# Forgetting attention taken head by head from PSUM, with the causal mask and the gates added by matmul

## The chip, the cores and the metric

One core of a Trainium2 chip runs the whole program. The metric is device time in microseconds (us) for one execution, as the median of several runs; lower is better.

## What is computed

Two blocks of a hybrid network on 256 tokens of width 1024, in fp32. The first has a mixer (a recurrent unit, gated linear attention, softmax attention) and a feed-forward layer. The second has a convolution layer, a feed-forward layer, *forgetting attention* and a last feed-forward layer. The change lies in the forgetting attention alone:

```python
def forgetting_attention(h, w_q, k, v, log_fcum, w_o):
    q = (h @ w_q).reshape(bsz, s, N_HEADS, HEAD_DIM).transpose(0, 2, 1, 3) * (HEAD_DIM ** -0.5)
    for i in range(s // Q_BLOCK):                      # two blocks of 128 queries
        logits = jnp.einsum("bhqd,bhkd->bhqk", qb, kb)
        logits = logits + log_fcum[:, :, q0:kend, None] - log_fcum[:, :, None, :kend]
        logits = jnp.where(kpos[None, :] <= qpos[:, None], logits, -jnp.inf)
        p = jax.nn.softmax(logits, axis=-1)
        outs.append(jnp.einsum("bhqk,bhkd->bhqd", p, vb))
    return o @ w_o
```

There are 16 heads of 64; `log_fcum` is the running sum of log sigmoid(h w_f + b_f) per head. The first query block sees 128 keys and the second 256, so a head has 128 x 128 and 128 x 256 logits, 384 columns in all.

## The kernel before

Every weight arrives as a *slot* of 128 x 2048 fp32 (1 MB). SP issues its load (`load`, L319) once the slot that held its landing place has been split; ScalarE rounds it to a high part (`high`, L730); VectorE subtracts for the low part (`low`, L1109); TensorE multiplies high by high and low by high. During the attention only two landing places are in use, since keys, queries and values are kept in the others. The order of work on each engine is written out by hand, engine by engine, with semaphores between.

TensorE's units in the attention: `f_slot` (a 256-column projection, 32 matmuls, L358 to L361), `t_half` (one weight slot of the output projection for one block of 128 tokens, 12 matmuls, L389), `fox_scores(g)` (four heads), `turn_probs` (12 transposes, L434), `weigh` (probabilities by values, L442 and L443). The 16 heads are four groups `g` of four. Each group shares PSUM banks 4 to 7, one bank a head, and bank 4 also takes the result of `weigh`. The scores of a head (`scores_of`, L427) are preceded by two matmuls of 16 rows (L659) that spread minus the running gate sum over all queries, once for its rounded high part and once for the rest.

VectorE then adds the query's own gate sum (`f_cols`, a transposed copy) and the causal mask while it moves the logits to SBUF (`fox_logits`, L1575), takes all maxima of the group at once (L1223), negates them, waits for ScalarE's eight exponentials (`exps`, L785), and divides (`divide`, L1230 and L1233). ScalarE copies the turned probabilities back (L794). Head 0 of the next group needs bank 4, and so waits until the result before it has been split (`weighed_low`, L1239).

Between these, VectorE works off eight `ada_step`s (L1157): each multiplies 1 MB of modulation weights, loaded by GpSimd's queue (`ada_load`, L1669) into a single place, so that a load is issued only after the step before it. The last two give the columns without which the next layer's `fold` and `ln_sum` (L1191) can't start. The recorded order of projections is k0, q0, k1, q1, k2, k3, q2, q3, then the output slots fo0 to fo3, then `gate2.0`, the first slot of the last feed-forward layer. On SP, the loads from `up2.0` on wait for the last group's scores.

Of the kernel before, what the change touches and what calls it, by code (L numbers as in the profile page):

```python
# [9 lines left out]
F32 = mybir.dt.float32  # L10
F32R = mybir.dt.float32r
# [30 lines left out]
        "zf", "k0", "q0", "k1", "q1", "k2", "k3", "q2", "q3"]  # L42
# [69 lines left out]
def weight_slots(t):  # L112
# [31 lines left out]
    for name in ("k0", "q0", "k1", "q1", "k2", "k3", "q2", "q3"):  # L144
        fox.append((name, f_source(t["w_k_2"] if name[0] == "k" else t["attn_w_q_2"][0], int(name[1]) * COLS)))
# [32 lines left out]
N_MASKS = 4 * P + 4  # L178


class Core:


    def __init__(self, nc, t):
# [60 lines left out]
        self.causal = view(work, 7 * D, 384)  # L245
# [57 lines left out]


# [4 lines left out]
def sync_program(c):  # L309
# [35 lines left out]
def tensor_program(c):  # L345
# [301 lines left out]
    pe.wait_ge(sig("fox_cum"), 1)
    for tb in range(NT):
        last = pe.transpose(ps[:, 4, tb * 16:tb * 16 + 16], c.ff[:, tb * P:(tb + 1) * P], c.ident[0:16, 0:16])
    last.then_inc(sig("f_turned"), 1)  # L650

    def fox_scores(g):
        for j in HEAD_ORDER:
            if j == 0 and g == 0:
                pe.wait_ge(sig("f_cols_ok"), 1)
            elif j == 0:
                pe.wait_ge(sig("split_lo"), SPLIT[f"fox{g - 1}"])
            for n in range(2):
                pe.matmul(ps[:, 4 + j, 0:P + S], c.pick[:, 4 * g + j:4 * g + j + 1].to_broadcast([16, P]), c.minus_f[n],  # L659
                          start=(n == 0), stop=False, skip_group_check=True)  # L660
            scores_of(j, head(c.qT[g], j), head(c.kT, 4 * g + j), False)
# [23 lines left out]
    weigh(c.fprobs_t, c.vN, 4, 3)
    pe.wait_ge(sig("probs_t"), 4)
# [5 lines left out]
    pe.wait_ge(sig("probs_t"), 5)  # L692
    fox_scores(3)
# [20 lines left out]
def scalar_program(c):  # L714
# [1157 lines left out]
```

## Time and profile before

| what | value |
|---|---|
| median of 3 runs | 1042.45 us (1038.97 to 1044.65) |
| the profiled execution | 1043.41 us, span 1042.1 us |
| TensorE busy, weight loads | 940.2 us (90%), 796.4 us (76%) |
| VectorE busy | 766.8 us (74%) |
| ScalarE busy | 488.7 us (47%) |
| mean granted TensorE clock | 0.939 of full speed |
| attention, from its first projection `zf` to `gate2.0` | about 685.65 to 840.65 us of the span |

A number such as L359 is a line of the kernel. The span runs from the first to the last instruction; the time of an execution is a little longer. A clock of 1.00 is 2.4 GHz, 0.50 is 1.2 GHz; a mean between them says how a stretch is divided between the two.

### The profile page before, as it was taken

Reading aid. Unit: us, or ns where it says so; the run is one execution under the profiler, and the core shown is the slowest. Engines: PE = TensorE matmul, PEld = TensorE weight load, DVE = VectorE, ACT = ScalarE, POOL = GpSimd, SP = SyncE. Lnnn points to the kernel's source line nnn. Section 1 sums busy time; section 2 is a strip of 40 time slices with the busy share of each in tenths; the row PEclk is TensorE's granted clock in tenths of the full one; section 3 lists DMA queues with packets and bytes.
Section 4 is the critical chain, followed back from the end, with each engine's and each line's share of the span. In section 5 each row is a group of like instructions: output and inputs, shape, how many; then the busy total and the mean of one; then the engine's idle time right before and its main releaser. Section 6 shows DMA issues by size and latency. Waiting matters only on the chain. (4 is left out here: it accounts for less than half of the span.)

```text
span 1042.1 us, 12587 instructions
## 1 busy us (share of the span) xinstructions
PE 940.2 (90%) x5018; PEld 796.4 (76%) x5018; DVE 766.8 (74%) x978; ACT 488.7 (47%) x633; POOL 80.0 (8%) x148
## 2 busy tenths in 40 slices
PE   3988867999999999988999999979987689999996
PEld 3877646888888888868888888767765478888885
DVE  5576685788787789975899878866766568756555
ACT  4465544544444555444544445655323365444451
POOL 1000512000000010010000000110000010000000
PEclk8989878999999999998999999998877799999999
DMA  8636344799898688646999993363543756766621
GB/s 287 202 115 210 121 141 137 283 325 316 308 325 221 226 295 272 229 141 208 328 327 320 317 326 122 88 223 117 202 162 115 248 180 230 209 210 214 211 100 41
DMA packets 128202, 225.43 MB, mean 216 GB/s; under 512 B 4864, under 2 KB 105360, under 8 KB 120848
## 3 DMA queue, kind: packets, MB, share of 16 engines
q1 hardware_dynamic: 117184, 156.31, 45.8%
q0 software_dynamic: 10496, 67.65, 17.9%
q8 instruction: 40, 0.66, 0.3%
q10 hardware_dynamic: 464, 0.66, 0.2%
q14 instruction: 18, 0.15, 0.1%
HBM read 223.54 MB, written 1.06 MB: 216 GB/s over the span
## 5 line engine op out<-in xcount | busy, mean ns | idle before, releaser
L1109 DVE TENSOR_TENSOR lo<-landing,hi 128x2048 fp32r<-128x2048 f32 x148 | 336.4, 2287 | 58.9 <-ACT hi L730 58.8
L359 PE MATMUL ps<-xs_a,hi 128*128 128x512 f32 x952 | 334.5, 400 | 9.2 <-DVE lo L1109 6.5
L730 ACT ACTIVATE hi<-landing 128x2048 fp32r<-128x2048 f32 x148 | 279.4, 1906 | 29.4 <-DMA landing<-in_w_in 15.6
L358 PE MATMUL ps<-xs_a,lo 128*128 128x256 f32 x833 | 234.0, 281 | 0.0
L359 PEld LDWEIGHTS ps<-xs_a,hi 128*128 128x128 f32 x952 | 174.4, 190 | 45.1 <-issue 7.4
L358 PEld LDWEIGHTS ps<-xs_a,lo 128*128 128x128 f32 x833 | 158.6, 190 | 5.4
L389 PE MATMUL ps<-hi,xs_b 128*128 128x512 f32 x480 | 139.1, 404 | 14.4 <-DVE xs_b L1239 5.0
L1157 DVE SCALAR_TENSOR_TENSOR landing<-landing,work 128x1024 f32<-128x1024 f32 x112 | 132.4, 1219 | 24.7 <-DMA landing<-in_ada 24.7
L359 PE MATMUL ps<-xs_b,hi 128*128 128x512 f32 x368 | 132.0, 406 | 4.5 <-DVE work L1147 3.1
L389 PEld LDWEIGHTS ps<-hi,xs_b 128*128 128x128 f32 x480 | 92.8, 195 | 35.6 <-issue 6.2
L389 PE MATMUL ps<-hi,xs_a 128*128 128x512 f32 x304 | 89.2, 408 | 8.8 <-DVE xs_a L1239 6.9
L358 PE MATMUL ps<-xs_b,lo 128*128 128x256 f32 x322 | 91.8, 285 | 0.0
L359 PEld LDWEIGHTS ps<-xs_b,hi 128*128 128x128 f32 x368 | 69.0, 194 | 19.7 <-DVE work L1147 3.4
L834 ACT ACTIVATE half<-ps 128x512 f32<-128x512 f32 x33 | 19.6, 594 | 124.4 <-PE ps L359 115.3
L389 PEld LDWEIGHTS ps<-hi,xs_a 128*128 128x128 f32 x304 | 59.4, 198 | 23.7 <-DVE xs_a L1239 7.1
L389 PE MATMUL ps<-lo,xs_b 128*128 128x512 f32 x240 | 76.5, 401 | 0.0
L375 PE MATMUL ps<-xs_a,hi 128*128 128x256 f32 x304 | 63.3, 311 | 7.8 <-DVE xs_a L1131 6.6
L1669 POOL DMA_DIRECT2D landing<-in_ada x56 | 29.9, 534 | 502.3 <-DVE landing L1157 502.2
L358 PEld LDWEIGHTS ps<-xs_b,lo 128*128 128x128 f32 x322 | 62.7, 195 | 2.2
L1271 DVE TENSOR_TENSOR work<-ps,half 128x512 f32<-128x512 f32 x33 | 22.8, 691 | 55.4 <-ACT half L834 55.3
L375 PEld LDWEIGHTS ps<-xs_a,hi 128*128 128x128 f32 x304 | 53.3, 214 | 10.5 <-issue 7.0
L389 PEld LDWEIGHTS ps<-lo,xs_b 128*128 128x128 f32 x240 | 46.8, 195 | 10.2
(243 smaller groups left out, 1069.0 us busy)
## 6 DMA issues: line engine op xcount, KB each, us to landing
landing<-in_ada POOLq DMA_DIRECT2D x56, 1024.0 KB, 5.3
landing<-in_ffn_w_gate SPq DMA_DIRECT2D x22, 1024.0 KB, 6.1
landing<-in_ffn_w_up SPq DMA_DIRECT2D x22, 1024.0 KB, 6.6
landing<-in_ffn_w_down SPq DMA_DIRECT2D x22, 1024.0 KB, 5.7
landing<-in_w_in SPq DMA_DIRECT2D x12, 1024.0 KB, 5.6
landing<-in_conv_w_in SPq DMA_DIRECT2D x12, 1024.0 KB, 6.4
landing<-in_w_ffn_gate SPq DMA_DIRECT2D x11, 1024.0 KB, 6.6
landing<-in_w_ffn_up SPq DMA_DIRECT2D x11, 1024.0 KB, 7.0
```

The costliest lines, as they stand in the source:

```text
L358: pe.matmul(out[:, 0:S], lo[:, h, w], xs[:, k, 0, :], start=False, stop=False)
L359: last = pe.matmul(out, hi[:, h, w], xs[:, k, :, :].rearrange("p a n -> p (a n)"), start=(k == 0), stop=(k == KB - 1))
L375: pe.matmul(out[:, :, tok], hi[:, h, w], xs[:, k, :, tok], start=(tb == 0 and k == 0), stop=False, skip_group_check=True)
L389: last = pe.matmul(ps[:, base + 2 * tb + side, :], xs[:, k0 + k, xpart, tok], w, start=first and k == 0 and xpart == 0 and wpart is hi, st ...
L730: act.activation(c.hi[:, n % NHL, :], c.raw[:, place, :], ACT.Copy).then_inc(sig("w_hi"), 1)
L834: act.activation(half[:, 0, :, :], ps[:, bank:bank + 2, S:2 * S], ACT.Copy).then_inc(sig("gate_low"), 1)
L1109: dve.tensor_tensor(c.lo[:, h, :], c.raw[:, place, :], c.hi[:, h, :].bitcast(F32), ALU.subtract).then_inc(sig("w_lo"), 1)
L1157: dve.scalar_tensor_tensor(w, w, 1.0, c.c_row, ALU.mult, ALU.mult, accum_out=total[:, 2 * part + b:2 * part + b + 1]).then_inc(sig("ada_mu ...
L1271: dve.tensor_tensor(c.gg[:, 0, :, :], ps[:, bank:bank + 2, 0:S], half[:, 0, :, :], ALU.add).then_inc(sig("gate_sum"), 1)
L1669: pool.dma_start(c.ada_raw[:, place, :].rearrange("p (k n) -> p k n", k=2), t["ada"][q].rearrange("p (k n) -> p k n", k=2)).then_inc(sig(f ...
```

## The change

- The query's own gate sum is no longer added (it is the same for a whole row, so the softmax is not changed by it): the transposed copy `f_cols` and its wait are gone.
- The two 16-row matmuls become one: `minus_f` is now one 128-row tile, zero but for the high part in rows 0 to 15 and the rest in rows 32 to 47, and `pick` has a 1 in both.
- The causal mask comes from a bf16 matmul of an identity by a 128 x 128 mask, written to the two diagonal pieces of the bank at once.
- The logits stay in PSUM. VectorE takes the maxima of one head from PSUM and negates them (`fox_max`), ScalarE takes the exponentials of that head from PSUM (`fox_exps`), VectorE divides that head (`fox_divide`). `weigh` waits for the copy of each head by itself.
- The factor 1/8 of the queries goes into the copy of the low half and into the sum (`q_sum`); four separate scalings go.
- The orders of TensorE, ScalarE and VectorE in the attention are rewritten; q1 comes before k1; the eight `ada_step`s are spread, the first one earlier; the second token half of fo0 is moved behind fo3's first half; `low(gate2.0)` now stands behind `ln_sum`, and `high(gate2.0)` behind `ln_squares`.
- SP waits, ahead of `up2.0`, for the last `weigh` too.
- Some small tiles are laid out anew (`masks`, `small`, `norm_cols`), which moves no instruction.

```diff
-    for name in ("k0", "q0", "k1", "q1", "k2", "k3", "q2", "q3"):
+    for name in FOX_BANK:
+FOX_BANK = {"k0": 2, "q0": 0, "q1": 2, "k1": 0, "k2": 2, "k3": 0, "q2": 2, "q3": 0}
...
     sp.wait_ge(sig("scores"), 4 * len(MOBA_G + FOX_G))
+    sp.wait_ge(sig("weighed"), len(MOBA_G + FOX_G))
...
+    def fox_scores(g):
+        for n, j in enumerate(HEAD_ORDER):
+            if g:
+                pe.wait_ge(sig("fox_copied"), 4 * g)
+            if g and j == 0:
+                pe.wait_ge(sig("split_lo"), SPLIT[f"fox{g - 1}"])
+            bank = ps[:, 4 + j, :]
+            pe.matmul(bank[:, 0:P + S], c.pick[:, 4 * g + j:4 * g + j + 1].to_broadcast([P, P]), c.minus_f[:, :],
+                      start=True, stop=False, skip_group_check=True)
+            pe.matmul(bank.rearrange("p (a n) -> p a n", a=2)[:, :, 0:P], c.ident16[:, :], c.mask16[:, None, :].to_broadcast([P, 2, P]),
+                      start=False, stop=False, skip_group_check=True)
+            scores_of(j, head(c.qT[g], j), head(c.kT, 4 * g + j), False)
...
     fox_scores(0)
-    f_slot("q1", 0, xs_b)
-    f_slot("k2", 2, xs_a)
-    turn_probs(c.fprobs, 2)
-    f_slot("k3", 0, xs_a)
-    weigh(c.fprobs_t, c.vN, 0, 2)
+    f_slot("k1", FOX_BANK["k1"], xs_a)
+    f_slot("k2", FOX_BANK["k2"], xs_a)
+    fox_turn(0)
+    fox_weigh(0)
+    f_slot("k3", FOX_BANK["k3"], xs_a)
     fox_scores(1)
-    f_slot("q2", 2, xs_b)
-    f_slot("q3", 0, xs_b)
-    turn_probs(c.fprobs, 3)
-    weigh(c.fprobs_t, c.vN, 4, 3)
+    f_slot("q2", FOX_BANK["q2"], xs_b)
+    fox_turn(1)
+    fox_weigh(1)
     fox_scores(2)
-    t_slot("fo0", 0, xs_a, 0, True)
-    t_half("fo1", 0, xs_a, 2, 0, False, False)
-    turn_probs(c.fprobs, 4)
-    weigh(c.fprobs_t, c.vN, 8, 4)
+    f_slot("q3", FOX_BANK["q3"], xs_b)
+    fox_turn(2)
+    fox_weigh(2)
     fox_scores(3)
+    t_half("fo0", 0, xs_a, 0, 0, True, False)
+    t_half("fo1", 0, xs_a, 2, 0, False, False)
+    fox_turn(3)
+    fox_weigh(3)
     t_half("fo2", 0, xs_a, 4, 0, False, False)
-    turn_probs(c.fprobs, 5)
-    weigh(c.fprobs_t, c.vN, 12, 5)
     t_half("fo3", 0, xs_a, 6, 0, False, True)
+    t_half("fo0", 0, xs_a, 0, 1, True, False)
...
+    def fox_max(g):
+        neg = c.soft[:, 0:8]
+        for n, j in enumerate(HEAD_ORDER):
+            dve.wait_ge(sig("scores"), 4 * FOX_G[g] + n + 1)
+            for tb, (block, width) in enumerate(QUERY_BLOCKS):
+                made = dve.tensor_reduce(neg[:, 2 * j + tb:2 * j + tb + 1], ps[:, 4 + j, block:block + width], AX.X, ALU.max)
+            step(made)
+            dve.tensor_scalar(neg[:, 2 * j:2 * j + 2], neg[:, 2 * j:2 * j + 2], -1.0, None, ALU.mult).then_inc(sig("fox_neg"), 1)
+
+    def fox_divide(g):
+        total = c.soft[:, 8:16]
+        for n, j in enumerate(HEAD_ORDER):
+            dve.wait_ge(sig("fox_exps"), 4 * g + n + 1)
+            step(dve.reciprocal(total[:, 2 * j:2 * j + 2], total[:, 2 * j:2 * j + 2]))
+            for tb, (block, width) in enumerate(QUERY_BLOCKS):
+                probs = c.fprobs[:, j, block:block + width]
+                made = dve.tensor_scalar(probs, probs, total[:, 2 * j + tb:2 * j + tb + 1], None, ALU.mult)
+            made.then_inc(sig("fox_probs"), 1)
...
     residual(1, 0)
-    residual(1, 1)
-    low(at["k1"])
     f_sum16("zf", 0, c.zf)
...
     low(at["fo0"])
-    f_sum("q2", 2, c.qT[2])
-    scale_query(2)
-    ada_step(q + 2)
+    weighed_low(c.xs_a, 2, "fox1")
+    fox_max(2)
+    fox_divide(2)
+    ada_step(q + 4)
     low(at["fo1"])
...
+    ln_sum(2, 0, 6, "fo3")
+    low(at["gate2.0"])
     ln_scale(2, 0, 13)
```

VectorE, between the third and the fourth group's softmax, before (L1233 divides, L1109 is `low`, L1157 the two halves of an `ada_step`, L1239 `weighed_low`, L1575 the first logits of the fourth group):

```order
L1233 TENSOR_SCALAR work<-work,soft 128x256
L1109 TENSOR_TENSOR lo<-landing,hi 128x2048 [waits w_hi] x2
L1157 SCALAR_TENSOR_TENSOR landing,ada_cols<-landing,work 128x1024 [waits ada_landed1]
L1157 SCALAR_TENSOR_TENSOR landing,ada_cols<-landing,work 128x1024
L1157 SCALAR_TENSOR_TENSOR landing,ada_cols<-landing,work 128x1024 [waits ada_landed1]
L1157 SCALAR_TENSOR_TENSOR landing,ada_cols<-landing,work 128x1024
L1239 TENSOR_TENSOR xs_a<-ps,xs_a 128x2x256 [waits split_hi]
L1575 SCALAR_TENSOR_TENSOR work<-ps,small,work 128x128 [waits scores,probs_t]
```

The two steps stand one behind the other, ahead of `weighed_low`, on which head 0 of the next scores waits. The same place now (L1626 divides, L1196 `ada_step`, L1148 `low`, L1608 `q_sum`, L1278 `weighed_low`, L1615 and L1617 `fox_max`):

```order
L1626 TENSOR_SCALAR work<-work,soft 128x256
L1196 SCALAR_TENSOR_TENSOR landing,ada_cols<-landing,work 128x1024 [waits ada_landed1]
L1196 SCALAR_TENSOR_TENSOR landing,ada_cols<-landing,work 128x1024
L1148 TENSOR_TENSOR lo<-landing,hi 128x2048 [waits w_hi]
L1608 SCALAR_TENSOR_TENSOR landing<-ps,half 128x512 [waits f_low]
L1278 TENSOR_TENSOR xs_a<-ps,xs_a 128x2x256 [waits split_hi]
L1196 SCALAR_TENSOR_TENSOR landing,ada_cols<-landing,work 128x1024 [waits ada_landed1]
L1196 SCALAR_TENSOR_TENSOR landing,ada_cols<-landing,work 128x1024
L1615 TENSOR_REDUCE soft<-ps 128x1 [waits scores]
L1615 TENSOR_REDUCE soft<-ps 128x1
L1617 TENSOR_SCALAR soft<-soft 128x2 [waits dve_step]
```

`weighed_low` has moved ahead of the second step, which now stands between it and the fourth group's maxima.

TensorE, from the output slot ahead of the fourth group's turn, before (L389 is `t_half` of fo2, L434 a transpose):

```order
L389 MATMUL ps<-hi,xs_a 128x512 [waits w_lo]
L389 MATMUL ps<-hi,xs_a 128x512
L389 MATMUL ps<-lo,xs_a 128x512 x2
L389 MATMUL ps<-hi,xs_a 128x512 x4
L389 MATMUL ps<-lo,xs_a 128x512 x2
L389 MATMUL ps<-hi,xs_a 128x512 x2
L434 MATMUL ps<-masks,work 128x128 [waits probs_ok]
```

And now (L393 is `t_half` of fo1, before which fo0's first half stands; L668 transposes, L677 and L678 weigh):

```order
L393 MATMUL ps<-hi,xs_a 128x512 [waits w_lo,split_lo]
L393 MATMUL ps<-hi,xs_a 128x512
L393 MATMUL ps<-lo,xs_a 128x512 x2
L393 MATMUL ps<-hi,xs_a 128x512 x4
L393 MATMUL ps<-lo,xs_a 128x512 x2
L393 MATMUL ps<-hi,xs_a 128x512 x2
L668 MATMUL ps<-masks,work 128x128 [waits fox_probs]
L668 MATMUL ps<-masks,work 128x128 x11
L677 MATMUL ps<-work,landing 64x256 [waits fox_copied]
L678 MATMUL ps<-work,landing 64x128
```

Two half slots instead of one lie between the last scores and the turn that needs their softmax, and each head of `weigh` has its own wait.

## Rows read from the trace of the kernel before

**Rows 1.** Busy time by stretch, attention: us, PE, PEld, DVE, ACT, POOL, clock, DMA.
```profile
685.00:841.00 156.00, 129.62 (x593) 98.17 (x591) 101.84 (x174) 63.77 (x125) 5.60 (x11) 0.81 0.49 171
```
**Rows 2.** Waits of PE between 685 and 841: us in total, times, longest.
```profile
PE ps L389 <- DVE xs_a L1239: 6.9, 1, 6.9
PE ps L659 <- DVE xs_a L1239: 6.5, 2, 5.4
PE ps L359 <- DVE work L1147: 3.1, 1, 3.1
...
PE ps L359 <- DVE lo L1109: 2.9, 1, 2.9
```
**Rows 3.** Timeline of PE: start, us, what; projection k1 with the next rows, one head's scores.
```profile
685.65 0.39 PE L359 MATMUL ps<-xs_a,hi 128*128 128x512 f32 x1
...
709.22 0.39 PE L359 MATMUL ps<-xs_a,hi 128*128 128x512 f32 x1
...
714.90 0.29 PE L649 MATMUL ps<-masks,work 16*128 16x16 f32 x2
...
716.42 0.61 PE L659 MATMUL ps<-minus_f,pick 16*128 16x384 f32 x2
716.96 0.92 PE L427 MATMUL ps<-landing 64*128 64x128 f32 x4
717.81 0.44 PE L659 MATMUL ps<-minus_f,pick 16*128 16x384 f32 x1
```
**Rows 4.** Timeline of PE: a turn, a weighing, six matmuls of an output slot, the next turn.
```profile
733.43 1.48 PE L434 MATMUL ps<-masks,work 128*128 128x128 f32 x12
...
740.43 0.66 PE L442 MATMUL ps<-work,landing 128*64 128x256 f32 x4
...
741.93 0.43 PE L659 MATMUL ps<-minus_f,pick 16*128 16x384 f32 x1
...
831.34 1.07 PE L389 MATMUL ps<-hi,xs_a 128*128 128x512 f32 x4
...
832.70 0.39 PE L389 MATMUL ps<-hi,xs_a 128*128 128x512 f32 x1
836.75 0.33 PE L418 MATMUL ps<-masks,work 128*128 128x128 f32 x1 [0.71 <-DVE work L1200]
```
**Rows 5.** Busy time by stretch, three stretches around scores (columns of rows 1).
```profile
716.00:720.00 4.00, 4.00 (x19) 2.26 (x18) 2.67 (x8) 0.97 (x1) 0.00 (x0) 1.00 0.81 263
720.00:724.00 4.00, 4.00 (x15) 2.97 (x15) 2.77 (x6) 0.00 (x0) 0.00 (x0) 0.57 0.00 1
767.00:785.00 18.00, 17.51 (x52) 11.30 (x53) 8.47 (x18) 2.59 (x10) 0.54 (x1) 0.53 0.44 159
```
**Rows 6.** Timeline of DVE: last logits of the first group to the next `low`.
```profile
721.21 0.74 DVE L1575 SCALAR_TENSOR_TENSOR work<-ps,small,work 128x128 f32<-128x128 f32 x2 [1.16 <-PE ps L427]
721.99 1.81 DVE L1223 TENSOR_REDUCE soft<-work 128x4 f32<-128x512 f32 x2
723.84 0.17 DVE L1225 TENSOR_SCALAR soft<-soft 128x8 f32<-128x8 f32 x1
727.70 0.20 DVE L1230 RECIPROCAL soft<-soft 128x8 f32<-128x8 f32 x1 [3.69 <-ACT work L785]
727.93 1.93 DVE L1233 TENSOR_SCALAR work<-work,soft 128x128 f32<-128x128 f32 x8
729.78 2.29 DVE L1109 TENSOR_TENSOR lo<-landing,hi 128x2048 fp32r<-128x2048 f32 x1
```
**Rows 7.** Timelines of POOL (an issued load) and DVE (the step that needs it).
```profile
795.80 0.54 POOL L1669 DMA_DIRECT2D landing<-in_ada  x1 [22.98 <-DVE landing L1157]
...
800.96 1.22 DVE L1157 SCALAR_TENSOR_TENSOR landing<-landing,work 128x1024 f32<-128x1024 f32 x1 [5.45 <-DMA landing<-in_ada]
```
**Rows 8.** Timeline of DVE: `ln_sum` after the attention, and its scaling.
```profile
830.73 1.23 DVE L1191 TENSOR_TENSOR work<-ps,work 128x1024 f32<-128x1024 f32 x1 [2.09 <-PE ps L389]
...
835.88 0.81 DVE L1200 TENSOR_SCALAR work<-work,norm_cols 128x1024 f32<-128x1024 f32 x1
```

More of the change, by code:

```diff
@@ new lines, in fox_turn, with fox_weigh @@
+    def fox_turn(g):
+        pe.wait_ge(sig("fox_probs"), 4 * (g + 1))
+        for j in range(4):
+            for n in range(3):
+                tr = pe.transpose(ps[:, 4 + j, n * P:(n + 1) * P], c.fprobs[:, j, n * P:(n + 1) * P], c.ident[:, :])
+            tr.then_inc(sig("fox_turned"), 1)
+    def fox_weigh(g):
+        for j in range(4):
+            pe.wait_ge(sig("fox_copied"), 4 * g + j + 1)
+            out = ps[64 * (j % 2):64 * (j % 2) + 64, 4, (j // 2) * S:(j // 2) * S + S]
+            v = slice(64 * (4 * g + j), 64 * (4 * g + j) + 64)
+            pe.matmul(out, c.vN[:, 0, v], c.fprobs_t[:, j, 0:S], start=True, stop=False, skip_group_check=True)
+            last = pe.matmul(out[:, P:S], c.vN[:, 1, v], c.fprobs_t[:, j, S:S + P], start=False, stop=True, skip_group_check=True)
+        last.then_inc(sig("weighed"), 1)
@@ L645, in tensor_program @@
     pe.wait_ge(sig("fox_v"), 1)
     pe.wait_ge(sig("fox_v_act"), 1)
[L647 to L661, printed above, removed]
@@ L789, in copy_probs @@
     def copy_probs(probs_t, group):
-        if group in MOBA_G[1:] or group in FOX_G[1:]:
+        if group:
             act.wait_ge(sig("weighed"), group)
@@ L1571, in fox_logits, with q_sum @@
-    def fox_logits(g):
-        def write(j, tb, out, scores):
-            h = 4 * g + j
-            mask = c.causal[:, P:] if tb else c.causal[:, 0:P]
-            return dve.scalar_tensor_tensor(out, scores, c.f_cols[:, tb * 16 + h:tb * 16 + h + 1], mask, ALU.add, ALU.add)
-        return write
+    def q_sum(g):
+        bank = FOX_BANK[f"q{g}"]
+        dve.wait_ge(sig("f_low"), SUM[f"q{g}"])
+        dve.scalar_tensor_tensor(c.qT[g], ps[:, bank:bank + 2, 0:S], DH ** -0.5, half[:, HALF_OF[f"q{g}"], :, :], ALU.mult, ALU.add).then_inc(sig("f_sum"), 1)
@@ L1578, in vector_program @@
     q = ADA_AT["fox"]
-    f_sum("q0", 0, c.qT[0])
-    scale_query(0)
+    low(at["k1"])
+    q_sum(0)
+    residual(1, 3)
+    ada_step(q)
     low(at["k2"])
-    f_sum("k1", 2, c.kT[:, 2:4, :])
-    dve.wait_ge(sig("f_turned"), 1)
-    dve.tensor_copy(c.f_cols, ps[:, 4, 0:32]).then_inc(sig("f_cols_ok"), 1)
-    dve.wait_ge(sig("f_cols_ok"), 1)
-    dve.wait_ge(sig("causal_ok"), 1)
-    logits(c.fprobs, c.soft, 2, fox_logits(0))
-    divide(c.fprobs, c.soft, 2)
+    q_sum(1)
+    fox_max(0)
+    fox_divide(0)
@@ L1612, in vector_program @@
[L1612 to L1613 removed]
+    q_sum(3)
+    weighed_low(c.xs_a, 4, "fox2")
+    ada_step(q + 5)
+    fox_max(3)
     low(at["fo2"])
+    fox_divide(3)
+    ada_step(q + 6)
+    weighed_low(c.xs_a, 6, "fox3")
     low(at["fo3"])
[L1616 to L1622 removed]
@@ L1623, in vector_program @@
     ada_step(q + 7)
-    weighed_low(c.xs_a, 6, "fox3")
-    low(at["gate2.0"])
     dve.wait_ge(sig("mods"), 13)
```

186 lines of the change are left out of this document (92 added, 94 removed).

## The prediction

> **What bounds the kernel now.** I read the busy time by stretch first, to see where TensorE, at 90% of the span, is not kept busy. In the attention it is busy for 129.6 of 156 us, at a mean clock of 0.81, and no other engine is fuller than VectorE with 101.8 [rows 1]. So 26.4 us are idle, and part of the rest runs at half speed. The waits tell who ends the idle time: VectorE, nearly always. The largest are an output slot for the last split (6.9), scores for the split before (6.5, one of 5.4), a projection for the zf sum (3.1) and one for its weights (2.9) [rows 2].
>
> Then I take TensorE's work at full clock from its timeline, in the stretch from zf (685.65) to the first turn for the next layer (836.75), 151.1 us [rows 3, 4]. A projection takes 714.90 - 709.22 = 5.68, and there are eight, and zf is half of one: 48.3. One head's scores repeat after 717.81 - 716.42 = 1.39, 16 of them: 22.2. Four turns of 1.48: 5.9. Four weighings of 741.93 - 740.43 = 1.50: 6.0. Six matmuls of an output slot take 832.70 - 831.34 = 1.36, so a half slot takes 2.72, and seven lie in the stretch: 19.0. With the transposed gate sums (0.15) that is 101.6. The remainder, 151.1 - 101.6 - 26.4 = 23.1, is what the half clock costs. The whole question is how much of 26.4 and 23.1 goes.
>
> **The work.** Per head one of two 16-row matmuls goes. The pair takes 716.96 - 716.42 = 0.54, one of them 0.27 [rows 3]; the 128-row one that stays is priced like it, 0.27. Its bounds are 0.17 below (a sixth of 1.36 for 512 columns [rows 4], scaled to 384) and 0.54 above. The mask matmul has 256 columns and no row of its own: half of a sixth of 1.36 is 0.11 below, 0.27 above; I take 0.12, since it streams fewer columns than any of them. So 16 x 0.27 = 4.3 and 0.15 go, 16 x 0.12 = 1.9 come: 99.0. Other bounds would move that by -2 to +7.
>
> **The softmax.** Before, a group's chain from its last logits to its divided probabilities is 721.21 to 729.86, 8.6 us, and 3.7 of them VectorE only waits for eight exponentials [rows 6]. Now VectorE's maxima of a head are two reductions from PSUM. The trace has none; the nearest are the reductions from SBUF (1.81 for 1536 columns, so 0.45 for 384) and the two logits instructions that read the same 384 columns of PSUM (0.74). I take 0.74, for the source, plus a negation of 0.17: 0.9 a head, 3.6 a group. Below, 0.65. A division is a reciprocal (0.20) and a quarter of 1.93: 0.7, so 2.8. Since four maxima precede the first division, ScalarE's pair of exponentials (3.69 / 4 = 0.92 a head) keeps step beside them. Last scores to probabilities falls from 8.6 to about 0.9 + 2.8 = 3.7, and VectorE's own time for a group from 3.0 + 1.8 + 0.2 + 0.2 + 1.9 = 7.1 to 6.4. The four query scalings hide in sums that are there anyway. The three small copies that ScalarE gets ahead of the FOXQ turn delay zf's weights by some 0.7; TensorE is then busy with value slots, and I charge 0.
>
> **The orders.** I laid VectorE's and ScalarE's new queues along the time line with these durations, `low` at 2.20, an `ada_step` at 2.3, a sum at 0.62, and a load that lands 800.96 - 795.80 = 5.2 after its issue [rows 6, 7]. What it gives for VectorE: the zf sum comes a residual and a `low` earlier, at 698, so q0 follows k0 at once. Maxima 0 start at 717.0 and its divisions end at 723.4, while k1 and k2 keep TensorE busy to 727.2: hidden. Group 1 runs 738.0 to 744.7 under q2; group 2 is held until `high(fo0)`, `low(fo0)` and the split of group 1, 755.0 to 761.4 under q3; group 3 is 771.4 to 780.0, with `low(fo2)` inside, and the two half slots end at 777.0. The steps stand so far apart that their loads have landed, but for 0.4 at the third, 1.9 at the sixth (ahead of maxima 3) and 1.3 at the eighth. So the splits that stand behind steps no longer come late: the waits of 5.4 and 6.9, behind steps whose load had only just been issued (5.45 of idle [rows 7]), go. (These times hold at full clock but for the fall behind k0; each later fall shifts what follows.) What is late next, on TensorE: 2.9 at k0 (weights, as before), 0.6 at the first scores, 0.5 at each weighing for the last copy (2.0), 0.9 and 1.0 at group 2, 1.5 at group 3 (q3's sum behind `low(fo1)`), 3.1 at its turn, 1.0 for fo3's weights, and 2.7 at the next layer's turn. That last one is the cost of an order: `ln_sum` starts at 790.8 when the eighth step is done, and `ln_scale` now stands behind `low(gate2.0)`, which waits for `high(gate2.0)`, which waits for the squares; so the scaling starts 8.4 behind `ln_sum` where it was 835.88 - 830.73 = 5.2 [rows 8]. Sum 15.7 for 26.4.
>
> SP's added wait ends with the last weighing at 782.8, some 14 us ahead of `high(up2.0)`; a load of 5.2 is hidden there. Without that cover its excess over 14 would count in full.
>
> **The clock.** It fell at 720, in the middle of the first scores, with TensorE busy for all of 716 to 724; in 720 to 724 it was 0.57, so 4.0 x 0.43 = 1.7 were lost [rows 5]. What had run before the fall was 16-row and 64-row matmuls, and no idle time. Scores remain, with one 128-row matmul more and one 16-row pair less. I charge the fall behind k0's wait (the wait stays) and one per scores group: 5 x 1.7 = 8.5. Bounds: 1.7, if full-height matmuls in every head keep the clock; 21.4, if all but the one behind the zf sum (gone) stay. The Trainium skill, "TensorE: Matmul & The Clock Gate", section "A second HAM failure mode: psum-queue depth-cycling", says that a TensorE which idles briefly between groups of matmuls while it cycles through PSUM banks swings between the two levels. That speaks against a scheme that waits per bank and head, and by it the sum would be the upper bound; the rows above agree that scores lower the clock, but show it without any idle time, so that waits alone aren't its cause here.
>
> **The sum.** 99.0 + 15.7 + 8.5 = 123.2 in place of 151.1: 27.9 saved. What follows the first turn is the same in both. The profiled execution took 1043.4 (its span and 1.3 around it), so 1015.5; it stands 1.0 above the median of the runs, which I leave.
>
> **Rivals.**
> - *The clock stays up* under the scores: 6.8 less, 1008.7. For it: the 128-row matmuls. Against it: 64-row score matmuls are still two thirds of the time.
> - *The clock falls as often as before*: 99.0 + 15.7 + 21.4 = 136.1, 15 saved, 1028.4. For it: 767 to 785, where it stayed at 0.53 through weighing and scores and 17.5 busy us [rows 5]; turn, weighing and scores of groups 2 and 3 now follow each other closely. Against it: projections between them.
> - *VectorE becomes the bound*: its queue is full from 703 on, with few gaps. If each head costs it an exponential's time more (0.9, by waits between the engines), groups 1 to 3 lengthen by 12 x 0.9 = 10.8: 1026.3. Together with the rival before it 1039.2, which is no change.
> - *Slower*: the clock falls at the first scores and rises only within projections. Then scores (19.8), turns, weighings and half slots (30.9) run at half speed, 50.7 more than 1008.7: 1059.4. It decides once over 40 are lost (1043.4 + 5.2 - 1008.7). Against it: before, 23.1 were lost in all.
>
> **How the numbers follow.** Forecast 0.50, clock up 0.14, clock as before 0.20, VectorE 0.09, both of these 0.04, slower 0.03. Half a per cent (5.2 us) is what a measurement here can tell from no change: faster 0.93, same 0.04, slower 0.03. The range 1006 to 1029 takes in the first four with the bounds of the work and of the maxima.
>
> **What would show it.** Right: no wait of TensorE over 3.5 between 700 and 813; the zf wait gone; maxima of a head near 0.9; the divided group 3.5 to 5 behind its last scores; `gate2.0` starting near 813; the clock at half for one short stretch per group. Wrong: a new wait of TensorE for a division or a copy under a projection; `ln_sum` held for the eighth step beyond 803; the loads of `up2.0` late; half clock over more than 25 us.

## The result, and the profile of the changed kernel

The changed kernel takes **1003.62 us** (median of 4 runs, 1003.54 to 1004.01) beside 1043.37 (4 runs) of the kernel before: ratio 0.9632, interval [0.9608, 0.9656]. The forecast was 1015.5 with a range of 1006 to 1029. The direction was right; the time lies 2.4 us under the range. The profiled execution took 1003.65, so 39.8 us were saved where 27.9 were forecast, and 38.2 of them lie in the stretch of the sum: from zf (685.05) to the next layer's first turn (798.00) it is now 113.0 us for 151.1. Of the other 1.6, 0.6 lie ahead of zf and 1.0 behind that turn, where the forecast had put nothing.

Busy time by stretch of the changed kernel (columns as in [rows 1]: us, PE, PEld, DVE, ACT, POOL, clock, DMA), first cut into parts, then the whole:

```profile
685.00:700.00 15.00, 11.35 (x63) 9.41 (x63) 9.64 (x8) 9.17 (x9) 0.00 (x0) 1.00 0.70 255
700.00:716.00 16.00, 15.46 (x82) 11.78 (x81) 14.68 (x20) 8.94 (x11) 0.54 (x1) 1.00 0.52 169
...
767.00:785.00 18.00, 15.79 (x82) 11.44 (x82) 15.02 (x35) 8.07 (x23) 2.14 (x4) 1.00 0.68 237
...
685.00:803.00 118.00, 107.74 (x589) 84.02 (x588) 93.99 (x186) 63.47 (x128) 5.61 (x11) 1.00 0.65 225
```

The clock column is what to see: 1.00 in every row, where the whole stretch had 0.81 [rows 1] and single stretches 0.57 and 0.53 [rows 5]. It did not fall even behind the wait for k0's weights at 690. VectorE does 7.8 us less, in 38 us less time.

TensorE's waits between 685 and 815 (total, times, longest), which answer to [rows 2]:

```profile
PE ps L422 <- DVE work L1239: 4.9, 2, 3.2
PE ps L363 <- DVE lo L1148: 2.3, 1, 2.3
PE ps L668 <- DVE work L1626: 1.6, 1, 1.6
PE ps L363 <- DVE work L1186: 1.4, 1, 1.4
PE ps L658 <- DVE xs_a L1278: 1.2, 1, 1.2
PE ps L658 <- DVE landing L1608: 0.8, 2, 0.5
PE ps L393 <- DVE lo L1148: 0.7, 1, 0.7
```

The waits of 5.4 and 6.9 behind steps are gone; the first row holds 1.70 at the end of the stretch and 3.2 behind it. Without that 3.2, 9.7 us of waiting are left of 26.4.

One head's scores on TensorE (start, us), for [rows 3], from one row L658 to the next:

```profile
710.87 0.44 PE L658 MATMUL ps<-minus_f,pick 128*128 128x384 f32 x1
711.15 0.28 PE L660 MATMUL ps<-mask,ident 128*128 128x256 bf16 x1
711.36 0.92 PE L431 MATMUL ps<-landing 64*128 64x128 f32 x4
712.21 0.44 PE L658 MATMUL ps<-minus_f,pick 128*128 128x384 f32 x1
```

A head repeats after 1.34, and TensorE does not wait between these heads (in group 2 it waits 1.25 ahead of the last one). VectorE's maxima of two heads and the first division of that group, for [rows 6]:

```profile
715.55 0.61 DVE L1615 TENSOR_REDUCE soft<-ps 128x1 f32<-128x128 f32 x2
...
716.27 0.61 DVE L1615 TENSOR_REDUCE soft<-ps 128x1 f32<-128x128 f32 x2
...
718.45 0.16 DVE L1623 RECIPROCAL soft<-soft 128x2 f32<-128x2 f32 x1
718.64 0.55 DVE L1626 TENSOR_SCALAR work<-work,soft 128x128 f32<-128x128 f32 x2
719.11 0.16 DVE L1623 RECIPROCAL soft<-soft 128x2 f32<-128x2 f32 x1
```

The maxima of a head take 716.27 - 715.55 = 0.72, a division 0.66, and VectorE never waits for an exponential: the row with 3.69 of idle [rows 6] has none that answers to it.

A turn and a weighing on TensorE, for [rows 4], up to the next projection; then the end of the stretch on VectorE, for [rows 7, 8]: the eighth step, `ln_sum`, gate2.0's split and `ln_scale`:

```profile
726.21 1.47 PE L668 MATMUL ps<-masks,work 128*128 128x128 f32 x12
727.61 0.70 PE L677 MATMUL ps<-work,landing 128*64 128x256 f32 x3
...
729.44 0.50 PE L363 MATMUL ps<-xs_a,hi 128*128 128x512 f32 x1
```

```profile
785.92 1.23 DVE L1196 SCALAR_TENSOR_TENSOR landing<-landing,work 128x1024 f32<-128x1024 f32 x1 [0.94 <-DMA landing<-in_ada]
...
788.93 1.22 DVE L1230 TENSOR_TENSOR work<-ps,work 128x1024 f32<-128x1024 f32 x1
...
794.73 2.29 DVE L1148 TENSOR_TENSOR lo<-landing,hi 128x2048 fp32r<-128x2048 f32 x1 [3.12 <-ACT hi L748]
...
797.13 0.81 DVE L1239 TENSOR_SCALAR work<-work,norm_cols 128x1024 f32<-128x1024 f32 x1
```

This weighing takes 729.44 - 727.61 = 1.83 for 1.50. The step waits 0.94 for its load where one waited 5.45, and the scaling starts 8.2 behind `ln_sum`, as the sum had it (8.4).

### The profile page after: what moved, and what is told of

It reads as the page before. It is cut to its first block, busy times and chain, and to the rows that moved or that the text cites. A ratio compares the mean times of both kernels' runs of the same rounds, so it can differ in the third digit from the quotient of the medians.

```text
span 1002.4 us, 12593 instructions
## 1 busy us (share of the span) xinstructions
PE 917.2 (92%) x5016; PEld 780.5 (78%) x5016; DVE 758.7 (76%) x989; ACT 488.2 (49%) x636; POOL 79.8 (8%) x147
## 4 chain that ended last, share of the span: by engine, by line
PE 63%; DVE 15%; ACT 9%; DMA 6%; issue 5%; POOL 1%; SPq 0%; ACTq 0%; DVEq 0%
PE ps L363 26%; PE ps L393 17%; PE ps L362 11%; DVE lo L1148 4%; ACT hi L748 3%; DMA landing<-in_ada 3%; PE ps L379 2%; DVE landing L1196 2%; PE ps L365 2%; PE ps L414 1%; DMA gate_rows<-ada_cols 1%; DMA landing<-in_w_in 1%; DMA landing<-in_attn_w_q 1%; PE ps L381 1%; PE ps L431 1%
## 5 line engine op out<-in xcount | busy, mean ns | idle before, releaser
L1148 DVE TENSOR_TENSOR lo<-landing,hi 128x2048 fp32r<-128x2048 f32 x148 | 336.5, 2288 | 66.2 <-ACT hi L748 66.1
L393 PE MATMUL ps<-hi,xs_b 128*128 128x512 f32 x480 | 139.0, 403 | 13.2 <-DVE xs_b L1278 5.0
L1196 DVE SCALAR_TENSOR_TENSOR landing<-landing,work 128x1024 f32<-128x1024 f32 x112 | 132.4, 1219 | 10.7 <-DMA landing<-in_ada 10.7
L363 PE MATMUL ps<-xs_b,hi 128*128 128x512 f32 x368 | 127.9, 397 | 2.8 <-DVE lo L1148 1.4
L393 PEld LDWEIGHTS ps<-hi,xs_b 128*128 128x128 f32 x480 | 92.8, 195 | 34.6 <-issue 6.2
L393 PE MATMUL ps<-hi,xs_a 128*128 128x512 f32 x304 | 84.7, 392 | 2.7 <-DVE lo L1148 2.0
L363 PEld LDWEIGHTS ps<-xs_b,hi 128*128 128x128 f32 x368 | 66.7, 188 | 16.8 <-issue 2.4
L393 PE MATMUL ps<-lo,xs_b 128*128 128x512 f32 x240 | 76.7, 402 | 0.0
L393 PEld LDWEIGHTS ps<-hi,xs_a 128*128 128x128 f32 x304 | 56.4, 188 | 16.0 <-issue 3.5
L393 PEld LDWEIGHTS ps<-lo,xs_b 128*128 128x128 f32 x240 | 46.8, 195 | 10.3
```

The source lines that it names most:

```text
L363: last = pe.matmul(out, hi[:, h, w], xs[:, k, :, :].rearrange("p a n -> p (a n)"), start=(k == 0), stop=(k == KB - 1))
L393: last = pe.matmul(ps[:, base + 2 * tb + side, :], xs[:, k0 + k, xpart, tok], w, start=first and k == 0 and xpart == 0 and wpart is hi, st ...
L1148: dve.tensor_tensor(c.lo[:, h, :], c.raw[:, place, :], c.hi[:, h, :].bitcast(F32), ALU.subtract).then_inc(sig("w_lo"), 1)
L1196: dve.scalar_tensor_tensor(w, w, 1.0, c.c_row, ALU.mult, ALU.mult, accum_out=total[:, 2 * part + b:2 * part + b + 1]).then_inc(sig("ada_mu ...
```

## The experiments

Two questions were open: why the clock did not fall, and which part of the change carries the 36 to 40 us. Each ratio is to the kernel before on the same chip (medians there 1038.3 to 1040.7). A score group is the scores of four heads.

**1. The gate matmul on 16 rows** (it leaves out the low part of the gates).

```diff
-            pe.matmul(bank[:, 0:P + S], c.pick[:, 4 * g + j:4 * g + j + 1].to_broadcast([P, P]), c.minus_f[:, :],
+            pe.matmul(bank[:, 0:P + S], c.pick[0:16, 4 * g + j:4 * g + j + 1].to_broadcast([16, P]), c.minus_f[0:16, :],
```

> The changed kernel (1003.6 us) with the gate matmul of each head on rows 0 to 15 alone (one 16-row matmul of 384 columns where there was one of 128 rows); it leaves out the low part of the gates. Nothing else moves. Theory 1, the 128 rows hold the clock up: it falls under the scores again, once per group; between 1.7 a fall (7) and the loss of the kernel before (20), so 1010 to 1024, with half clock in all four score stretches. Theory 2, the order holds it (projections between the light work, no wait over 2.3): the clock stays at 1.00 from 690 to 810, 1003.6 within 1.

1012.91 (1011.59 to 1014.06), ratio 0.9751 [0.972, 0.9781]. Busy time by stretch, around the first scores (708 to 715) and those of group 2 (753 to 762):

```profile
700.00:709.00 9.00, 9.00 (x52) 7.47 (x51) 8.06 (x12) 6.00 (x9) 0.00 (x0) 1.00 0.39 129
709.00:715.00 6.00, 6.00 (x22) 3.19 (x21) 5.97 (x11) 1.46 (x2) 0.54 (x1) 0.79 0.79 266
715.00:721.00 6.00, 6.00 (x24) 5.19 (x24) 5.36 (x21) 4.94 (x17) 0.00 (x0) 0.64 0.66 240
...
757.00:769.00 12.00, 11.53 (x39) 8.64 (x39) 11.16 (x31) 5.24 (x17) 0.54 (x1) 0.58 0.30 91
```

The clock falls at 712, with TensorE busy for all of 700 to 721, and again at 743, 756 and 777: in all four groups (at 743 just behind the last head), and only 0.47 us of waiting lies in any. Theory 1 holds, and theory 2 alone falls. Over the whole execution the mean clock of its four runs was 0.952 to 0.963, beside 0.966 to 0.971 of the changed kernel's four, so this does not hang on one trace. The mask matmul, which has 128 rows too, stands in every head here and did not hold the clock up. Its heads show something else. Columns as before:

```profile
708.20 0.43 PE L658 MATMUL ps<-minus_f,pick 16*128 16x384 f32 x1
708.56 0.28 PE L660 MATMUL ps<-mask,ident 128*128 128x256 bf16 x1
708.78 0.92 PE L431 MATMUL ps<-landing 64*128 64x128 f32 x4
709.63 0.44 PE L658 MATMUL ps<-minus_f,pick 16*128 16x384 f32 x1
```

The mask matmul starts 0.36 after a 16-row one and 0.28 after a 128-row one, at the same 384 columns. A head takes 1.43 for 1.34, so 16 x 0.09 = 1.4 us are work. (It is the step from 16 rows to 128 that costs this, not the 16 rows: see experiment 2.) By the clock column TensorE loses some 15 us between 685 and 787 (12.37 x 0.11, 6 x 0.21, 6 x 0.36, 10 x 0.17, 11.53 x 0.42 and 12 x 0.28, the first, fourth and last from stretches not shown), and its waits shrink from 9.7 to 4.9, so that about 11 should be left; 9.3 were measured (1012.91 - 1003.62).

**2. The kernel before with the 128-row gate matmul.**

```diff
-            for n in range(2):
-                pe.matmul(ps[:, 4 + j, 0:P + S], c.pick[:, 4 * g + j:4 * g + j + 1].to_broadcast([16, P]), c.minus_f[n],
-                          start=(n == 0), stop=False, skip_group_check=True)
+            pe.matmul(ps[:, 4 + j, 0:P + S], c.pick[:, 4 * g + j:4 * g + j + 1].to_broadcast([P, P]), c.minus_f[:, :],
+                      start=True, stop=False, skip_group_check=True)
```

> The kernel before (1043.4 us) with one zero-padded 128-row gate matmul per head in place of two of 16 rows; order, softmax and waits stay. Theory 1, the rows hold the clock: the half-clock stretches at 720, 748 and 767 to 785 go, 10 to 16 us, and 4.3 us of work with them: 1023 to 1029. Theory 2, the order: the clock still falls in the same places, only the work (16 x 0.27 = 4.3, up to 8 where it ran at half clock) goes: 1035 to 1040.

1038.3, ratio 0.9989 [0.997, 1.0007]: no change, and in the range of theory 2. Busy time by stretch:

```profile
709.00:739.00 30.00, 30.00 (x171) 23.45 (x169) 21.76 (x38) 14.88 (x29) 0.88 (x2) 1.00 0.41 141
739.00:742.00 3.00, 0.87 (x5) 0.47 (x4) 2.34 (x3) 0.60 (x1) 0.20 (x1) 1.00 0.64 197
742.00:750.00 8.00, 7.42 (x23) 5.73 (x24) 5.20 (x12) 2.29 (x11) 0.00 (x0) 0.57 0.48 188
...
760.00:777.00 17.00, 14.60 (x45) 9.24 (x46) 10.32 (x20) 1.64 (x6) 0.54 (x1) 0.60 0.54 189
```

The fall in the first scores (at 720 before [rows 5], here 711 to 716) is gone; the falls behind waits (2.71 us ahead of 742, 2.84 ahead of 762) are as before. So the rows do not help where a wait stands in or ahead of the group. Of the work, less went than the 4.3 forecast. One head on TensorE:

```profile
711.46 0.44 PE L658 MATMUL ps<-minus_f,pick 128*128 128x384 f32 x1
711.83 0.92 PE L427 MATMUL ps<-landing 64*128 64x128 f32 x4
712.68 0.45 PE L658 MATMUL ps<-minus_f,pick 128*128 128x384 f32 x1
```

A head takes 1.22 for 1.39, 2.7 us less over 16, and the waits of TensorE up to the next layer's turn add up to 29.5 for 26.3, which takes that back. The rows also put the 0.36 of experiment 1 in its place. Ahead of the 128-row mask matmul the gate matmul takes 0.36 with 16 rows and 0.28 with 128; ahead of the 64-row scores it takes 0.54 / 2 = 0.27 with 16 [rows 3] and 0.37 with 128. So neither height is the shorter one: some 0.1 more goes by where a matmul of 128 rows and one of fewer follow each other.

**3. Three parts of the kernel before, alone and together.** The zf sum ahead of a residual and a split (e5); the steps spread, one to a place, the first four each a place sooner (e7); steps and 128 rows (e8); all three (e11).

```diff
     residual(1, 0)
-    residual(1, 1)
-    low(at["k1"])
     f_sum16("zf", 0, c.zf)
...
+    residual(1, 1)
+    low(at["k1"])
...
-    ada_step(q + 4)
-    ada_step(q + 5)
     weighed_low(c.xs_a, 4, "fox2")
...
+    ada_step(q + 5)
...
     ada_step(q + 6)
-    ada_step(q + 7)
     weighed_low(c.xs_a, 6, "fox3")
+    ada_step(q + 7)
```

> The kernel before with only the zf sum (and the copy ahead of it) moved ahead of one residual and the split of k1's weights. The wait of 3.1 us before q0 goes, and the fall of the clock behind it (703 to 709 at 0.72, 1.7 us): 1038.5 to 1040.5. Rival: k1's weights or the first scores come as much later, and nothing is saved: 1042 to 1044.

> The kernel before (1040.1 us on this chip) with the eight modulation steps spread in VectorE's queue: the first ahead of k2's split, each later one a place earlier, the sixth behind the split of group 2, the eighth behind the split of group 3. If the order of the steps made the waits before scores 3 (5.4) and before fo3 (6.9), these shrink to under 2 each: 1030 to 1034. Rival: the chain of the softmax sets the stage, and the waits come back before the turns or the weighings: 1037 to 1041.

> The kernel before with both single parts: the steps spread and one 128-row gate matmul per head. Alone they saved about 6 and 2. If the parts add up: 1031 to 1033, with the clock still falling behind the waits that are left. If the rows pay only where the waits are gone (the clock falls behind a wait whatever the rows): 1022 to 1029, with no fall in scores that no wait of over 1 us precedes.

> The kernel before with three single parts: the zf sum early, the steps spread, one 128-row gate matmul per head. TensorE's order and the softmax of a whole group stay. If the single parts carry the saving and only block each other: the wait for the zf sum (6.8 without it) goes too, 1024 to 1028. If the waits are those of TensorE's order (a softmax of a group with one half slot beside it, a weighing that waits for q3's scaling): the waits before the second weighing, turn 3 and the next layer's turn take what is saved, 1029 to 1033.

The zf sum alone: 1038.97, ratio 0.9994 [0.9972, 1.0016]; its wait shrank to 1.9, and the wait before fo3 grew from 6.9 to 8.0. The steps alone: 1033.87, 0.9951 [0.9934, 0.9968]; with the rows 1032.24, 0.9919 [0.9901, 0.9937]; all three 1030.22, 0.994 [0.9918, 0.9962]. By the ratios the last two can't be told apart. The expectation that the rows pay once the steps' waits are gone was wrong: new waits stand in their place. For the clock, the pair e7 and e8 differs in the rows alone. In their first and fourth score groups, with no wait over 1 us, the clock column reads 0.50 in e7 (first fence) and 1.00 in e8 (second):

```profile
714.00:715.00 1.00, 1.00 (x3) 0.56 (x4) 0.72 (x2) 0.00 (x0) 0.00 (x0) 0.50 0.86 261
792.00:793.00 1.00, 1.00 (x4) 0.82 (x4) 1.00 (x2) 0.00 (x0) 0.00 (x0) 0.50 1.05 356
```

```profile
715.00:716.00 1.00, 1.00 (x5) 0.50 (x4) 0.98 (x3) 0.05 (x1) 0.00 (x0) 1.00 1.00 401
792.00:793.00 1.00, 1.00 (x5) 0.48 (x4) 1.00 (x1) 0.00 (x0) 0.00 (x0) 1.00 0.93 257
```

TensorE's largest waits with all three:

```profile
PE ps L434 <- DVE work L1234: 7.2, 1, 7.2
PE ps L418 <- DVE work L1201: 4.2, 1, 4.2
PE ps L442 <- DVE landing L1570: 3.9, 1, 3.9
```

The last turn now waits 7.2 for the divisions of group 3 (only one half slot lies beside its softmax), the next layer's turn 4.2, the second weighing 3.9 for q3's scaling. These are TensorE's order and the softmax by groups.

**4. The changed kernel with its softmax by groups again.**

```diff
-            act.wait_ge(sig("fox_neg"), 4 * g + n + 1)
+            act.wait_ge(sig("fox_neg"), 4 * g + 4)
...
-            dve.wait_ge(sig("fox_exps"), 4 * g + n + 1)
+            dve.wait_ge(sig("fox_exps"), 4 * g + 4)
```

> The changed kernel with the softmax group by group again: the first exponential of a group waits for all four maxima, the first division for all eight exponentials. If overlap head by head was worth what the sum says, the turns of groups 1 to 3 come 1.4, 2 and 1.5 us later, and the clock falls behind some of these waits (1.7 each): 1008 to 1013, with waits of TensorE for the division before the turns. Rival: projections cover it, as in group 0: 1003.6 to 1005.

1011.55, ratio 0.9741 [0.9708, 0.9773], 7.9 us over the changed kernel by the medians (11 by the ratios). Its waits:

```profile
PE ps L658 <- DVE landing L1608: 4.0, 2, 2.1
PE ps L668 <- DVE work L1626: 2.5, 2, 1.2
```

Two turns wait 1.2 each for divisions, and the scores of groups 2 and 3 wait 2 each for a query sum, which stands behind the divisions in VectorE's queue. Group 0 stays hidden; one fall comes in the scores, at 770.

**5. The same, with VectorE writing the scores to SBUF as well**, two copies a head ahead of its maxima.

```diff
+            for block, width in QUERY_BLOCKS:
+                dve.tensor_copy(c.fprobs[:, j, block:block + width], ps[:, 4 + j, block:block + width])
             for tb, (block, width) in enumerate(QUERY_BLOCKS):
                 made = dve.tensor_reduce(neg[:, 2 * j + tb:2 * j + tb + 1], ps[:, 4 + j, block:block + width], AX.X, ALU.max)
```

> The changed kernel with the softmax group by group and VectorE writing each head's scores to SBUF ahead of its maxima, two copies a head, 3 us a group as the logits did before; order of TensorE, rows, mask in PSUM and steps stay as in the changed kernel. It differs from the kernel before with three parts (1030.2) by TensorE's order, from the group by group version (1011.6) by the copies. If VectorE's time counts in groups 1 to 3: 2 to 3 us each more, 1017 to 1021, and TensorE's order is worth the other 9 to 13. If the copies fit into the waits for scores: 1011 to 1014, and the order is worth 16 to 19.

1019.24, ratio 0.9797 [0.9765, 0.9828]. From the kernel before with three parts to this one the ratio falls by 1.4%, some 15 us, and the median by 11.0. That is TensorE's order (and, not separated from it, the orders of the other engines that go with it, the mask in PSUM and the query scaling). The copies are worth 0.6%, the softmax by heads 1.1 to 1.2%, and the three parts 0.6%; by the medians 7.7, 7.9 and 8.0 us. Each of these steps is uncertain by 0.3 to 0.4%, which is what the two ways of reckoning differ by. This run also has two falls that the tally below counts against the rows: at 760, and at 709 in its first scores.

```profile
709.00:720.00 11.00, 11.00 (x34) 7.96 (x34) 8.34 (x24) 2.50 (x13) 0.54 (x1) 0.53 0.63 217
```

**6. The last four steps in pairs again, in the changed kernel.**

```diff
-    ada_step(q + 4)
     low(at["fo1"])
     q_sum(3)
+    ada_step(q + 4)
+    ada_step(q + 5)
     weighed_low(c.xs_a, 4, "fox2")
-    ada_step(q + 5)
...
     ada_step(q + 6)
+    ada_step(q + 7)
     weighed_low(c.xs_a, 6, "fox3")
     low(at["fo3"])
-    ada_step(q + 7)
```

> The changed kernel with its last four modulation steps in pairs again, as before: the fifth and sixth together ahead of the split of group 2, the seventh and eighth together ahead of the split of group 3. If the steps' places carry the saved waits: the sixth and eighth wait some 5 us for a load issued only when the step before is done; TensorE waits some 6 us before the last head of group 3 and 8 to 10 for fo3's split, and the clock falls behind these waits: 1013 to 1018. Rival: other work of TensorE covers it, or the steps' chain ends at the same time anyway: 1004 to 1007.

1017.33, ratio 0.9777 [0.976, 0.9794]: 13.7 us over the changed kernel (14.0 over its second run, on the same chip), as expected, though fo3 waits less than the 8 to 10 written down. VectorE's sixth and eighth step (start, us, idle before), then TensorE's waits:

```profile
772.88 1.23 DVE L1196 SCALAR_TENSOR_TENSOR landing<-landing,work 128x1024 f32<-128x1024 f32 x1 [5.21 <-DMA landing<-in_ada]
...
792.05 1.23 DVE L1196 SCALAR_TENSOR_TENSOR landing<-landing,work 128x1024 f32<-128x1024 f32 x1 [5.58 <-DMA landing<-in_ada]
```

```profile
PE ps L393 <- DVE lo L1148: 6.2, 1, 6.2
PE ps L658 <- DVE xs_a L1278: 6.1, 2, 4.9
```

The places of these four steps are worth twice in the new order what those of all eight are in the old (13.7 against 5.9). My reading, which no run tests by itself, is that nothing else stands in the way there; experiment 3 shows what does in the old.

**7. Without the mask matmul** (no causal mask).

```diff
-            pe.matmul(bank.rearrange("p (a n) -> p a n", a=2)[:, :, 0:P], c.ident16[:, :], c.mask16[:, None, :].to_broadcast([P, 2, P]),
-                      start=False, stop=False, skip_group_check=True)
```

> The changed kernel without the matmul that adds the causal mask to each head's scores (so no mask: the softmax runs over all keys of the block). Per head the scores then consist of the 128-row gate matmul and the 64-row score matmuls. If one full-height matmul per head is enough for the clock, only work goes, 16 times 0.12 to 0.21: 1000.2 to 1001.7, clock 1.00 in the scores that no wait precedes. If the mask matmul was needed for the clock too, it falls in two to four score groups at 1.7 to 3.4 each, and the kernel is no faster: 1004 to 1012.

1003.45 (998.84 to 1006.23), ratio 0.9654 [0.9615, 0.9692]: no faster, but the trace shows no loss in the scores either. A group takes 4.85 (704.14 to 708.99), so a head 1.21 and the mask 0.13; the clock fell once, at 748, behind a wait of 1.6. So the gate matmul alone holds the clock up where no wait comes, which the mask matmul alone did not (experiment 1). Of its four runs the shortest is the one traced, so where the others lost time can't be told.

**8. The changed kernel again.**

> The changed kernel once more, for a second trace of its clock. If 128 rows per head hold the clock, no fall begins in scores that no wait of over 1 us precedes; falls begin behind waits only, in none to two places: 1002 to 1006.

1003.29 (998.05 to 1005.1), ratio 0.9626 [0.9593, 0.9659]. In this trace the clock does fall, twice in the attention:

```profile
690.00:700.00 10.00, 7.38 (x35) 6.14 (x34) 7.42 (x6) 9.02 (x11) 0.00 (x0) 0.83 0.52 175
700.00:735.00 35.00, 35.00 (x203) 28.31 (x201) 29.10 (x54) 17.54 (x34) 1.61 (x3) 1.00 0.61 203
...
753.00:761.00 8.00, 7.38 (x24) 5.62 (x25) 7.25 (x28) 5.23 (x17) 0.00 (x0) 0.57 0.39 131
```

Both falls begin in waits (2.62 up to 695.7, 1.26 up to 753.6). They lose 7.38 x 0.17 = 1.3 and 7.38 x 0.43 = 3.2 us. But the wait at turn 3 shrinks from 1.60 to 0.37 with them, and the stretch from zf (683.17) to the next layer's turn (798.02) takes 114.9, only 1.9 more than in the first trace. So a fall is partly taken out of the waits that follow; that there was none at all was particular to the first trace.

**A tally of all traces.** I counted, in the 17 traces, each score group that began at full clock (62 of 68), and whether a fall began in it, in a wait just ahead or within 0.2 us behind it. With 16-row gate matmuls and no wait over 1 us: 9 groups, 9 falls. With 128 rows and no such wait: 36 groups, 2 falls, both in experiment 5. With 128 rows and a wait over 1 us in the group: 13 groups, 11 falls. With 16 rows and such a wait: 4 of 4. Other things differ between these kernels too, but three pairs differ in the rows of the gate matmul alone: the changed kernel and experiment 1, the kernel before and experiment 2, e7 and e8. In the six groups that have no wait over 1 us in either kernel of a pair, the clock fell with 16 rows and not with 128.

**9. Orders on VectorE and ScalarE.** The next layer's scaling ahead of gate2.0's split (e4); with it steps exchanged with splits of weights, at k3 and q2 too, fo2's split behind the divisions of group 3, and on ScalarE group 3's exponentials ahead of fo2's weights (e10, repeated as c2); three more exchanges behind the attention (e12).

```diff
-    low(at["gate2.0"])
     ln_scale(2, 0, 13)
+    low(at["gate2.0"])
...
-    low(at["q3"])
     ada_step(q + 3)
+    low(at["q3"])
     q_sum(2)
-    low(at["fo0"])
     weighed_low(c.xs_a, 2, "fox1")
+    ada_step(q + 4)
     fox_max(2)
     fox_divide(2)
-    ada_step(q + 4)
+    low(at["fo0"])
     low(at["fo1"])
```

> The changed kernel with the next layer's scaling ahead of the split of gate2.0's weights in VectorE's queue. If TensorE's wait of 1.7 us before the next layer's first turn is the price of that order: the wait goes, and 1.2 to 1.7 us are saved, 1002 to 1002.5. Rival: gate2.0's weights then come some 1 us later and TensorE waits for them behind the turns instead, 1003.3 to 1004.

> The changed kernel with the scaling of the next layer ahead of gate2.0's split, the second to fifth modulation steps ahead of the splits of weights behind which they stand, the split of group 1 ahead of fo0's weights, both fo0 and fo1 splits behind the divisions of group 2, and fo2's behind those of group 3. The waits before the last head of group 2 (1.25), before turn 3 (1.6) and before the next layer's turn (1.7) go or shrink, and the eighth step ends 2 us earlier: 999 to 1001.5. Rival: fo2's and fo3's weights then land late and the waits move there: 1003 to 1006.

> The version with the steps and splits reordered once more, beside the changed kernel on the same chip: 3 to 4 us faster than it, 999 to 1001.

> The reordered version with three more exchanges at the start of the next layer: up2.0's split behind the first block's turned input and the second block's sum, the squares of the second block ahead of gate2.1's weights, and gate2.1's split behind the second scaling. The waits of 2.2 before gate2.0 and of 2 to 3 before the second turn shrink: 1 to 2 us saved, 997.3 to 998.5. Rival: up2.0's weights are then late by as much: 999 to 1000.5.

The scaling alone: 1003.6 (999.95 to 1005.67), ratio 0.9657 [0.963, 0.9684]; the wait of 1.70 is gone, but gate2.0 then waits 1.19 for its turned input, much as the rival had it for its weights, and nothing is saved. The exchanged order: 999.86 and again **999.32** (997.71 to 1000.65), ratio 0.9603 [0.9588, 0.9618], beside 1003.29 of the changed kernel on that chip; TensorE has no wait over 1 us in its four score groups, and the clock falls in none of them in either trace. By medians it is 4 us faster, though the two intervals overlap. The further exchanges: 999.23 (0.9632 [0.9615, 0.9648]), nothing more; up2.0's weights came 3.3 late in place of the waits removed.

## Why the prediction missed, point by point

Against the forecast's own sum of 123.2 (99.0 work, 15.7 waits, 8.5 clock) the stretch shows 103.3, 9.7 and 0. Two terms were too high, by 14.5 together, and one too low by 4.3, which hid part of the miss.

- **The clock** (8.5, measured 0 and, in the second trace, 4.5). The step that failed: "I charge the fall behind k0's wait (the wait stays) and one per scores group: 5 x 1.7 = 8.5." Of the rival "the clock stays up" the prediction said "for it: the 128-row matmuls", and put 0.14 on it; the runs show it was the right one (e1, and the pairs of the tally). That rival alone (1008.7) would still have been 5.1 too high; the rest is the waits. The argument against it, that 64-row matmuls are two thirds of the time, did not hold: they stayed there and the clock stayed up. The trace of before had the hint: the fall at 720 with no idle time [rows 5] came in the group whose gate matmuls had 16 rows. But it could not tell 16 rows from 64. The bound of 1.7 that the prediction gave for this case was the right place to look; the weight on it was wrong. That nothing at all was lost, and not 4.5, is the first trace's luck.
- **The Trainium skill** ("TensorE: Matmul & The Clock Gate", section "A second HAM failure mode: psum-queue depth-cycling") would have made the clock swing with waits at every bank, the upper bound of 21.4. Here the waits at most heads were nil and the clock 1.00; but where a wait over 1 us stood in a score group, 15 of 17 groups fell. So the traces agree with its rule for such waits; the falls with 16 rows came without one (9 of 9 groups).
- **The waits** (15.7, measured 9.7, and some 1.4 of the four weighings now counted as work). The failed sizes: maxima of a head 0.9, measured 0.72, and a division 0.7, measured 0.66, so a group's chain is 5.5 for 6.4. Group 2 took 754.71 to 760.26 and group 3, with a split inside, 770.35 to 778.09, each 0.9 less than laid out, which is most of what is gone at scores 3 (0.22 for 1.5) and at turn 3 (1.60 for 3.1). That the smaller waits at group 2 (1.25 for 1.9), at k0 (2.29 for 2.9) and at the next turn (1.70 for 2.7) come from them is not shown; at group 2 the split stood behind fo0's weights. I had priced the two reductions from PSUM at the logits' 0.74; they take 0.61, nearer the lower bound (0.65 with the negation). Where I had put nothing, 1.35 is left for the zf sum before q0.
- **The work** (99.0, measured 113.0 - 9.7 = 103.3). The gate matmul saved less than "one of them 0.27": without the mask a head takes 1.21 to 1.23 where it took 1.39, so 0.16 to 0.18. The 0.27 was right for a 16-row matmul among low ones; a 128-row one in front of 64 rows takes 0.37 (experiment 2). The mask's 0.12 was right (1.34 - 1.21 = 0.13). The turns' 1.48 was the busy time of a row: from a turn's start to what follows it was 1.23 (733.43 to 734.66) and is 1.40 to 1.46 now, 0.3 less than summed. Heads are 1.6 above the sum over 16; the weighings, 1.67 to 2.05 each for 1.50 with the waits for copies inside them, add some 1.4; the rest, some 1.5, lies in half slots (the seven take 20.0 for 19.0) and projections, and was not followed further.
- **Right**: the steps' waits of 5.4 and 6.9 went because of the steps' places (e3 brings them back as 4.9 and 6.2); group 0's softmax is hidden under two projections; no wait exceeds 3.5; VectorE did not become the bound. The last wait was the order of `ln_scale` (e4 removes it), but 1.19 of its 1.70 come back behind it.
- **The range.** 1006 took in the clock rival but not the waits' sizes together with it: of the 15.7, the 6.5 at groups 2 and 3 and at turn 3 stand behind one VectorE queue in which the same two prices recur; a low bound on them moves several waits at once.

What stays open: how TensorE's order divides from the other orders, the mask in PSUM and the query scaling (11 to 15 us together), and why two groups fell at 128 rows in experiment 5.

## What to carry to other kernels

Read the order of the work and the height of the matmuls as one resource: padding a 16-row matmul to 128 rows cost nothing here, where another 128-row matmul follows it, and kept the clock up in 34 of the 36 groups without a wait of a microsecond, but in only 2 of the 13 with one. Undo a part in the changed kernel as well as doing it alone in the old one: the steps' places were worth 6 us in the old order and 14 in the new, the zf sum nothing in the old. Waits that hang on the same few instruction prices need one common bound, not a bound for each.

## What the runs showed of the hardware

- A 16-row matmul of 384 columns is about as long as a 128-row one (0.27 [rows 3] and 0.28), but some 0.1 more goes by where 128 rows and fewer follow each other: 0.36 from 16 rows to 128 (experiment 1), 0.37 from 128 to 64 (experiment 2).
- TensorE's granted clock fell to half with no idle time where 16-row gate matmuls stood among the 64-row score matmuls (e1 at 712, 743 and 777, although each head had a 128-row mask matmul of 256 columns too), and hardly where the gate matmul had 128 rows (2 of 36 groups).
- VectorE's reductions that read PSUM take 0.61 for 384 columns, less than the two logits instructions that read the same columns and write SBUF (0.74 [rows 6]).
- Two traces of one kernel differ in where the clock falls in the attention (nowhere, and at 695 and 753), at 1003.65 and 1004.78 us.
